# Second and third branch gates stored before their sigmoid, which ScalarE makes when they return from memory

**Profiler page.** One profiled execution on the slowest core, in us unless ns is written; L12 is line 12 of the kernel. 1 busy time (PEld: TensorE's weight loads), 2 busy tenths in 40 slices (PEclk: granted clock), 3 DMA queues, 4 the chain that ended last, 5 costly groups with the idle time before them and its releaser, 6 DMA issues.

```text
span 3173.7 us, 45241 instructions
## 1 busy us (share of the span) xinstructions
PE 3116.7 (98%) x17568; PEld 2880.7 (91%) x17568; DVE 1546.3 (49%) x3147; ACT 1189.5 (37%) x2666; POOL 511.2 (16%) x879
## 2 busy tenths in 40 slices
PE   7999999999999999999999999999999999999999
PEld 7999998898888999999999998988888989999998
DVE  4556237655565343443464452376545643443434
ACT  4344444466543221221243444444665422111211
POOL 1211422122251000000002124212223510000000
PEclk9999999999999999999999999999999999999999
DMA  5334444444484221212243344434344831221212
GB/s 195 117 120 124 142 140 139 136 126 129 133 203 140 67 74 46 79 50 69 63 138 118 107 146 136 147 126 144 120 125 141 214 123 51 80 65 55 79 40 73
DMA packets 273466, 358.49 MB, mean 113 GB/s; under 512 B 27536, under 2 KB 210000, under 8 KB 273288
## 3 DMA queue, kind: packets, MB, share of 16 engines
q1 hardware_dynamic: 213736, 179.41, 19.2%
q0 software_dynamic: 59552, 176.68, 17.9%
HBM read 264.42 MB, written 91.59 MB: 112 GB/s over the span
## 4 chain that ended last, share of the span: by engine, by line
PE 84%; DVE 6%; ACT 4%; DMA 3%; issue 2%; POOL 1%; SPq 0%; ACTq 0%; DVEq 0%; POOLq 0%
PE ps L2019 21%; PE ps L1938 18%; PE ps L1940 17%; PE ps L1939 17%; PE ps L2090 2%; PE ps L2138 1%; PE ps L2064 1%; PE ps L2075 1%; PE ps L2164 1%; PE ps L2123 1%; PE ps L2052 1%; ACT wh L1216 1%; DVE wl L1524 1%; PE ps L2186 1%; DMA stage<-gate_t 1%
## 5 line engine op out<-in xcount | busy, mean ns | idle before, releaser
L1938 PE MATMUL ps<-wh,xh 128*128 128x384 f32 (+2 forms) x1440 | 531.8, 369 | 9.2 <-DVE xl L1543 8.1
L1940 PE MATMUL ps<-wh,xl 128*128 128x384 f32 (+2 forms) x1440 | 518.0, 360 | 0.0
L1939 PE MATMUL ps<-wl,xh 128*128 128x384 f32 (+2 forms) x1440 | 517.3, 359 | 0.0
L1938 PE MATMUL ps<-xh,wh 128*128 128x384 f32 x1280 | 444.6, 347 | 6.8 <-ACT stage L1227 5.0
L1940 PE MATMUL ps<-xh,wl 128*128 128x384 f32 x1280 | 429.6, 336 | 0.0
L1939 PE MATMUL ps<-xl,wh 128*128 128x384 f32 x1280 | 429.3, 335 | 0.0
L1524 DVE TENSOR_TENSOR wl<-wraw,wh 128x1024 fp32r<-128x1024 f32 (+2 forms) x208 | 232.9, 1121 | 329.4 <-ACT wh L1216 329.1
L2019 PE MATMUL ps<-xl,wh 128*128 128x384 f32 x1280 | 325.0, 334 | 0.0
L2019 PE MATMUL ps<-xh,wl 128*128 128x384 f32 x1280 | 324.9, 334 | 0.0
L2019 PE MATMUL ps<-xh,wh 128*128 128x384 f32 x1280 | 324.7, 334 | 0.0
L1888 DVE SCALAR_TENSOR_TENSOR arena<-arena,ps 128x768 f32<-128x768 f32 x44 | 42.0, 955 | 545.8 <-ACT arena L1473 545.8
(11 more groups left out here) (233 smaller groups left out, 5193.9 us busy)
## 6 DMA issues: line engine op xcount, KB each, us to landing
wraw<-in_w_in SPq DMA_DIRECT2D x96, 512.0 KB, 3.7
wraw<-in_w_ffn_in SPq DMA_DIRECT2D x88, 512.0 KB, 4.3
wraw<-in_w_in SPq DMA_DIRECT2D x72, 384.0 KB, 3.3
wraw<-in_w_ffn_out SPq DMA_DIRECT2D x44, 512.0 KB, 3.9
qkv_a<-stage POOLq DMA_DIRECT2D x108, 192.0 KB, 2.2
gate_t<-stage POOLq DMA_DIRECT2D x96, 192.0 KB, 2.5
stage<-gate_t POOLq DMA_DIRECT2D x78, 192.0 KB, 4.1
mix_t<-stage POOLq DMA_DIRECT2D x52, 192.0 KB, 4.3
```

The costliest lines, as they stand in the source:

```text
L1938: pe.matmul(out, ah, bh, start=first, stop=False)
L1939: pe.matmul(out, ah, bl, start=False, stop=False)
L1940: return pe.matmul(out, al, bh, start=False, stop=last)
```

**Starting point.**

| | us |
|---|---|
| three runs, median (lowest to highest) | 3174.55 (3174.33 to 3175.59) |
| the profiled execution: its time, its span | 3175.74, 3173.7 |
| TensorE busy | 3116.7 (98%) |
| VectorE busy | 1546.3 (49%) |
| ScalarE busy | 1189.5 (37%) |
| GpSimd busy | 511.2 (16%) |
| TensorE's share of the chain that ended last | 84% |

**Computes.**

```python
xn = rms_norm(x, norm1_g)
proj = xn @ w_in
(a_q, a_k, a_v, b_c, b_v, b_o, b_g, c_q, c_k, c_v, gate_pre) = jnp.split(proj, IN_OFFSETS, axis=-1)
...
gates = jax.nn.sigmoid(gate_pre).reshape(Bn, S, N_BRANCH, D_MODEL)
y_a = o_a @ w_branch[:A_WIDTH]
y_b = o_b @ w_branch[A_WIDTH:A_WIDTH + B_WIDTH]
y_c = o_c @ w_branch[A_WIDTH + B_WIDTH:]
mixed = gates[:, :, 0] * y_a + gates[:, :, 1] * y_b + gates[:, :, 2] * y_c
x = x + mixed @ w_out

hg, hu = jnp.split(rms_norm(x, norm2_g) @ w_ffn_in, 2, axis=-1)
return x + (jax.nn.silu(hg) * hu) @ w_ffn_out
```

**Modification.** The gates of the second and third branch go to memory as the product gives them: ScalarE only copies the bank to the staging slot. When such a gate has come back, ScalarE makes the three operations of the sigmoid in place in its buffer, at the branch job before the one that uses it (the first two at the first job of the second branch), and signals `gate_s`; VectorE's product waits for that in place of the load. The first branch's gates stay as they were. `sigmoid` itself is unchanged. `MIXES` numbers the branch jobs in order, and the rest of the diff is the final count of the new semaphore.

```diff
+RAW_GATE = MIXES["branch", 1, 0, 0]
...
+        gate_s = sem("gate_s")
...
                         elif kind == "gate":
                             dst = stage_slot(step)[:, 0:HALF_TOK]
                             act.wait_ge(d_done, past(layer, d_done) + n + 1)
-                            sigmoid(dst, ps_bank(n)[:, 0:HALF_TOK]).then_inc(act_staged, 1)
-                        elif kind == "branch" and step[1] == 2:
+                            if step[1] == 0:
+                                sigmoid(dst, ps_bank(n)[:, 0:HALF_TOK]).then_inc(act_staged, 1)
+                            else:
+                                act.activation(dst, ps_bank(n)[:, 0:HALF_TOK], ACT.Copy).then_inc(act_staged, 1)
+                        elif kind == "branch" and step[1] > 0:
                             i = MIXES[step]
+                            for g in range(i + (i > RAW_GATE), min(i + 2, len(MIXES))):
+                                e = gated[g % GSLOTS]
+                                act.wait_ge(gate_in[g % GSLOTS], past(layer, gate_in[g % GSLOTS]) + 16 * (g // GSLOTS + 1))
+                                sigmoid(e, e).then_inc(gate_s, 1)
+                            if step[1] == 1:
+                                return
                             act.wait_ge(mixed, past(layer, mixed) + i + 1)
                             act.activation(mix_rows(True, step[2])[:, HALVES[step[3]]], gated[i % GSLOTS], ACT.Copy
                                            ).then_inc(r_hi, 1)
...
                         elif kind == "branch":
                             i = MIXES[step]
                             e = gated[i % GSLOTS]
-                            dve.wait_ge(gate_in[i % GSLOTS], past(layer, gate_in[i % GSLOTS]) + 16 * (i // GSLOTS + 1))
+                            if i < RAW_GATE:
+                                dve.wait_ge(gate_in[i % GSLOTS], past(layer, gate_in[i % GSLOTS]) + 16 * (i // GSLOTS + 1))
+                            else:
+                                dve.wait_ge(gate_s, past(layer, gate_s) + i - RAW_GATE + 1)
                             dve.wait_ge(d_done, past(layer, d_done) + n + 1)
                             ins = dve.tensor_tensor(e, ps_bank(n)[:, 0:HALF_TOK], e, ALU.mult)
```

More of the change, by code:

```diff
@@ L751, in build @@
             22, "f_hi": 22, "f_in": 22, "f_lo": 22, "f_out": 132, "gain1_in": 16, "gain2_in": 16, "gate_in0": 160,
[L752 to L755, removed]
[3 rows of a table removed]
-            "x_new": 12, "x_saved": 16}
+            "gate_in1": 160, "gate_in2": 160, "gate_in3": 144, "gate_in4": 144, "gate_s": 32, "h_ready": 48, "h_rstd":
+            48, "h_scaled": 48, "h_sq": 48, "h_ss": 48, "m_dif": 6, "m_exp": 6, "m_loaded0": 48, "m_loaded1": 48,
+            "m_out": 6, "mix_stored0": 112, "mix_stored1": 112, "mix_stored2": 96, "mix_stored3": 96, "mix_stored4": 96,
+            "mixed": 48, "n_hi": 12, "n_lo": 12, "n_rstd": 12, "n_tr": 12, "n_xn": 12, "nmx_out": 16, "part_in0": 96,
[3 rows of a table added]
+            16, "x_new": 12, "x_saved": 16}
         def past(layer, sem_):
```

**Predicted.** TensorE was taken to set the pace in the gate stage, with less room from the branches on. The sum was 2 x (2.5 + 2) - 1 = 8 us more, giving 3182.5 us, range 3175 to 3196.

**After the run.** Run time went up by 0.85%.

| | before | after |
|---|---|---|
| four runs each, median (lowest to highest), us | 3174.5 (3174.33 to 3175.59) | 3201.93 (3198.49 to 3202.79) |
| ratio, 95% interval | | 1.0085 (1.007 to 1.01) |
| profiled execution: its time, its span, us | 3175.74, 3173.7 | 3202.79, 3201.0 |

The account below looks back on a forecast made before the run.

Parts of the forecast that it names:

- the direction: Whole kernel: slower at chance 0.58, within 0.2% at 0.32, faster at 0.10.
- the place where ScalarE holds what is queued behind it: End of the second branch: the sigmoid adds 1.55 us behind a gate's return, holding mixer steps; 1 to 3 us a layer.
- the third branch: There ScalarE needs 2.1 us a job, without slack for weight splits, so VectorE can't catch up; 2 to 3 us a layer.
- the gate stage gives nothing back: Second and third gates: ScalarE loses some 34 us of work, but at most 1 us comes back over both layers.

**Why the prediction was wrong.**

**The main cause.** The change made the kernel 27.4 us slower (1.0085 of the time before), and 25.1 us of it lie in the second branches of the two layers, 12.6 and 12.5 us. There the steps of mixer C's attention stand between the branch jobs, and ScalarE and VectorE wait for each other in turn: an exponential on ScalarE needs a row maximum from VectorE, which stands in VectorE's order behind a gate product and a low part of the weights, which need ScalarE. The change put a sigmoid of 1.55 us, and a wait for a gate's return, in ScalarE's order between these waits. The same work with nobody waiting for it, and no wait for the gate, cost 20.1 us; the wait and the signals with a copy of one column for work cost 11.0 us. Both at once, in the change, cost 27.4, less than their sum: with the sigmoids ScalarE waited 1.7 us for gates in the second branch of layer 0, without them 12.7.

**The order of each engine.** The Trainium skill says ("PSUM — Partial Sum Buffer", section "Engine vs sequencer instructions"): "ScalarE/VectorE/GpSimdE queues are strict FIFO." The trace agrees: with the sigmoids made on a buffer that nobody reads, VectorE still stood 3.92 us before a weight split and 5.27 us before a copy that needed no gate, while ScalarE made one sigmoid ahead of the split and two ahead of the copy.

**Right: the direction, and the place where ScalarE holds what is queued behind it.** The prediction said that a sigmoid of 1.55 us stands behind the gate's return and that ScalarE, waiting in order, holds the mixer's steps. That is the mechanism.

**Wrong: its size.** It was put at 1 to 3 us a layer, from one row, a wait of 2.26 us for a gate at the end of the second branch. It measured 12.6 and 12.5. The step that failed was to price the wait at the one place where VectorE was already waiting, instead of adding up ScalarE's work over the second branch and following one round of the mixer's steps. ScalarE was busy only 19.82 of 44 us there, but most of its idle time was waiting, 15.7 us of it for VectorE's row maxima. With the sigmoids its work came to 44.02 us, as much as the branch had lasted, and 11.6 us of waits remained on top: that makes 55.6 of the 57.0 us that the branch now took. Six rounds from one exponential to the next, of 5.1 to 7.2 us, grew to 7.0 to 8.7, each by 1.3 to 2.4 us where one sigmoid takes 1.55, together by 10.2 us.

**Wrong: the third branch.** The prediction put 2 to 3 us a layer on it, since ScalarE would have 2.1 us of work for a job every 2.09 us. With the third branch alone changed the kernel took 1.0001 of the time before (0.9991 to 1.001). The 2.09 us was the pace of jobs that follow each other closely; over the whole branch the sixteen products had started 2.6 us apart on average in layer 0 (39.2 us from first to last). So ScalarE had room: with its sigmoids it was busy 33.04 of 38.45 us. The mixer's exponentials are over in this branch, and VectorE's catching up slowed only from 1.53 us a job to between 1.53 and 1.94. The work of ScalarE was counted in the branch that had room for it, and not in the one that had none.

**Right: the gate stage gives nothing back.** At most 1 us over both layers was allowed for; storing the gates raw without any sigmoid took 0.9993 of the time (0.9983 to 1.0002). TensorE had been idle for 0.5 of 255 us there, so some 34 us a layer less work on ScalarE had nothing to shorten.

**Not the cause: TensorE's clock.** The clock fell in the second branch after TensorE had been left with little to do, in windows of 4 us of the kernel after (us, busy and count, clock, DMA share, GB/s):

```profile
912.00:916.00 4.00, 1.13 (x7) 1.00 1.03 264
916.00:920.00 4.00, 4.00 (x18) 0.57 0.71 151
920.00:924.00 4.00, 4.00 (x26) 1.00 0.61 142
```

That is near the lower level (1.2 of 2.4 GHz), and 18 matmuls in place of 26 in those 4 us. The Trainium skill ("TensorE: Matmul & The Clock Gate", section "What's actually happening") has the same two levels, the lower one after idling. The trace agrees. But the clock did not set the length of the branch where the runs let it be told: with the sigmoids made on a buffer that nobody reads, the second branch took 54.95 us in layer 0 and 54.96 in layer 1, and the clock over them was not the same:

```profile
892.00:948.00 56.00, 50.76 (x296) 47.37 (x296) 30.08 (x68) 44.60 (x123) 29.09 (x43) 0.94 0.75 174
2476.00:2532.00 56.00, 50.76 (x307) 45.97 (x306) 29.69 (x67) 45.67 (x125) 28.08 (x41) 1.00 0.78 182
```

**What stays open.** How the 12.6 and 12.5 us part between the work and the wait for the return when both are there: they stand in for each other. How much is owed to the order of the turns and how much to ScalarE having no room left: no run gave the second branch the same work in another place with room for it. With the weight splits put ahead of the sigmoids a round shortened by 1.13 us, and the next grew by 0.87, waiting for a gate; the whole took 1.0079 (1.0063 to 1.0096), not to be told from the change's 1.0085. The third branch of layer 1 took 3.0 us more in the change, but 0.6 more with its own sigmoids alone; where the rest comes from is not shown. Whether sigmoids two jobs ahead, with loads as much earlier, would come out even was not tried.

**What to carry to other kernels.**

Idle time of an engine that waits in turn with another is not free. Before work is moved to such an engine, add up its old and new work in each stretch against the stretch's length, and follow one round of its waits in the timeline to see whether the work lands between the wait it comes from and the one it must answer. "One job ahead" in a program's order is not one job ahead in time when the engine is itself held up by steps that stand in between. The same work in a stretch with room and without such turns may cost nothing, so test the stretches one by one.

**What the runs showed of the hardware.**

A dependency was not needed for most of the loss: three operations of about 0.52 us a job on a buffer that nobody reads, at the same place in ScalarE's order, cost 20.1 us, against 27.4 us with the dependency. And taking a wait away moved it: in the second branch of layer 0 VectorE had waited 28.0 us for ScalarE, 13.8 of it for sigmoids; with no wait for a sigmoid left it waited 23.0 us, for the next two things behind them in ScalarE's order.
